# Placing the drains of woven projections behind attention half steps, in pieces, and spacing the three steps of a pair's gated rows

## The chip, the cores and the metric

One core of a Trainium2 chip runs the whole program. The metric is device time in microseconds (us), lower is better; a kernel's time is the median of its runs. Engines are named as in the profile: PE (TensorE matmuls), PEld (weight loads), DVE (VectorE), ACT (ScalarE), POOL (GpSimd) and SP (which issues the weight DMAs).

## What is computed

Two layers of a three-branch attention block, then one block of a gated recurrence with dilated attention and a feed-forward part, on 512 tokens of width 1024, all in float32. The change touches the first two layers alone. Cut to what matters:

```python
h = rms_norm(x, g_pre)
p = h @ w_in                       # q, k, v, gate of three branches
ya = diff_attention(qa, ka, va)    # 4 heads, two softmaxes subtracted
yb = stick_breaking_attention(qs, ks, vs)   # 8 heads
yc = forgetting_attention(qf, kf, vf, cum_log_f)  # 8 heads
y = concat([ya * silu(ga), yb * silu(gs), yc * silu(gf)]) @ w_out
x = x + rms_norm(y, g_post)
```

## The kernel before

Each float32 product is made of three matmuls on operands split into a rounded high part and a low part (`three`, L640 to L649). ScalarE writes the high part, VectorE the low part.

**Dense groups.** A projection is a group of blocks; a block holds 256 rows of one weight panel of 512 columns, comes by one DMA of 512 KB, is rounded by ACT (`high`, L899) and gets its low part from POOL (L627). A group's four output tiles lie in PSUM banks 0 to 3, tile j in bank j, for every group. So the first block of the next group (k = 0) waits, tile by tile, until tile j of the group before has been taken out of bank j (`product`, the wait on `earlier(("dense", gi, j))`). Taking it out is the **drain**: for q and k (`qk`) ACT writes the high parts (L1013 four copies for a q tile, L1016 two for a k tile) and DVE then the low parts (L1368, L1372) and frees the bank; for v of the second and third branch ACT writes the high part (L973) and DVE the low part (L1316) and frees the bank; for the gate `g` ACT alone applies Silu (L980), with a table load ahead and one behind (L1003); for the output projection `o` DVE copies or adds (L1331, L1334).

**Attention.** The three branches ("diff", "sb", "fox") run one after the other in each layer, each as 18 or 19 steps of two half steps (`("att", l, kind, n, part)`). In half step 0 of step n, PE makes the scores of unit n (L749 to L758, into banks 4 and 5) and transposes the first map of unit n-1 (L771, into bank 6); half step 1 transposes the second map into the same bank 6. ACT softens the scores (L1051, L1044, L1045) and copies the transposed map out (L1069, L1075); DVE takes maxima (L1424), scans (L1411, L1412) and the low part of the map (L1463), which frees bank 6. The unit's width falls from 512 to 128 keys in four steps and begins again. "diff" has its values (L788) and the norm of a row (L1080 to L1082 on ACT, L1481 on DVE) in half step 0, and nothing on PE in half step 1 but the transposition of a pair's finished rows (`heads_turn`, L823).

**Order.** `plan()` writes one list, STEPS, and every engine walks through it in that order; an engine takes its own part of each entry, strictly in turn. `weave` deals the dense blocks among the half steps, two tiles at a time (a half block, 12 matmuls): in each segment of half steps the blocks come evenly, and a drain stands directly behind its group's last half block, so ahead of the next half step:

```python
while rest and (seen < math.ceil(n * (i + 1) / (upto - at)) or rest[0][0] != "block"):
    seen += rest[0][0] == "block"
    out.append(rest.pop(0))
out.append(other)
```

**Gating a pair.** At the steps in HEADS_AT a pair of heads is finished in half step 1, all three parts in one place: DVE multiplies with the gate into `y_tmp` (L1510, or L1532 for "diff"), ACT rounds it (`heads`, L1107), DVE subtracts for the low part (L1513, L1536) and waits in between.

Of the kernel before, what the change touches and what calls it, by code (L numbers as in the profile page):

```python
# [41 lines left out]
HEADS_AT = {"diff": (10, 13, 16, 18), "sb": (11, 12, 14, 17), "fox": (13, 14, 15, 17), "dil": (8, 13, 17, 18)}  # L42
# [6 lines left out]
def plan():  # L49
# [3 lines left out]
    def dense(tag, rows, orient, **more):  # L53

        g = dict(tag=tag, n=rows // BC, orient=orient, index=len(groups), first=len(blocks), **more)
        groups.append(g)
        out = []
        for k in range(g["n"]):
            out.append(("block", len(blocks), len(groups) - 1, k, (0, 1, 2, 3)))
            blocks.append((len(groups) - 1, k))  # L60
        out.append(("drain", len(groups) - 1))
        return out

    def weave(segments, others):

        out, at = [], 0
        for dense_steps, upto in segments:
            rest = [half for st in dense_steps
                    for half in ([st[:4] + ((0, 1),), st[:4] + ((2, 3),)] if st[0] == "block" else [st])]
            n, seen = sum(st[0] == "block" for st in rest), 0  # L70
            for i, other in enumerate(others[at:upto]):
# [4 lines that stand above are left out]
            out += rest  # L76
            at = upto
        return out
# [19 lines left out]
    for l in range(DEPTH):  # L98
# [6 lines left out]
        for ki, kind in enumerate(KINDS):  # L105
# [26 lines left out]
    steps += weave(parts + [(first_mix[:2], len(lru))], lru) + first_mix[2:]  # L132
# [52 lines left out]
    for st in steps:  # L185
        if st[0] == "drain":
            g = groups[st[1]]
            for j in range(4):
# [91 lines left out]
def build(nc, x, wstream, w_ff, f_bias, lam_vec, subln, gains, post_gains, masks, ident_in, sel_in, rope1, positions,  # L280
# [255 lines left out]
    def values_before(gi):  # L536

        n = 0
        for st in STEPS:
            if st == ("drain", gi):  # L540
                return n
# [52 lines left out]
    with nc.Block() as block:  # L594
# [290 lines left out]
        def _(act):  # L885
# [63 lines left out]
            def drain(gi):  # L949
# [14 lines left out]
                for j in range(4):  # L964
# [198 lines left out]
            for st in STEPS:  # L1163
# [3 lines left out]
                elif st[0] == "drain":  # L1167
                    drain(st[1])
# [14 lines left out]
                elif st[0] == "att":  # L1183
# [16 lines left out]
                    else:  # L1200
# [5 lines left out]
                        if n in HEADS_AT[kind]:  # L1206
                            heads(l, kind, HEADS_AT[kind].index(n))
# [22 lines left out]
        def _(dve):  # L1230
# [75 lines left out]
            def drain(gi, tiles=range(4)):  # L1306
                g = GROUPS[gi]
                tag = g["tag"]
                if tag == "qk" and g["orient"] == "feat":
                    for j in range(4):  # L1310
                        qk_low(g, j, ("dense", gi, j))
# [193 lines left out]
            def gated(l, kind, p):  # L1505
# [5 lines left out]
                dve.wait_ge(s_gated, MARKS["gated", (l, kind, p)])  # L1511
# [5 lines left out]
            def heads(l, kind, p):  # L1517
# [11 lines left out]
                if p == 0:  # L1529
# [4 lines left out]
                dve.wait_ge(s_y_high, MARKS["y_high", (l, kind, p)])  # L1534
                dve.wait_ge(*drained(("Y", l, kind, p)))
                nc.vector.tensor_tensor(y_hl[:, p, 1, :], y_tmp[:, :], y_hl[:, p, 0, :].bitcast(f32), ALU.subtract)\  # L1536
                    .then_inc(s_y_low, 1)
                dve.wait_ge(s_y_low, MARKS["y_low", (l, kind, p)])
# [102 lines left out]
            for st in STEPS:  # L1641
                if st[0] == "drain":
                    if st[1] not in LAST:
                        drain(st[1])
# [15 lines left out]
                elif st[0] == "att":  # L1660
# [18 lines left out]
                    else:  # L1679
# [12 lines left out]
                        if n in HEADS_AT[kind]:  # L1692
# [115 lines left out]
```

## Time and profile before

| | us |
|---|---|
| median of 3 runs | 1999.86 (1999.07 to 2000.43) |
| the profiled execution | 1998.55 |
| its span, first to last instruction | 1996.7 |
| PE busy | 1897.4 |
| ACT busy | 906.2 |
| DVE busy | 778.3 |
| POOL busy | 661.8 |

The span is what the trace shows; the execution's own time has 1.85 us around it. In layer 0 the "diff" steps lie from 95 to about 206 us, "sb" from there to about 342, "fox" to about 478; layer 1 repeats them some 502 us later. Matmuls overlap, so the time of one matmul in the trace is longer than the distance from its start to the next one's.

### The profile page before, as it was taken

Reading aid. Unit: us, or ns where it says so; the run is one execution under the profiler, and the core shown is the slowest. Engines: PE = TensorE matmul, PEld = TensorE weight load, DVE = VectorE, ACT = ScalarE, POOL = GpSimd, SP = SyncE. Lnnn points to the kernel's source line nnn. Section 1 sums busy time; section 2 is a strip of 40 time slices with the busy share of each in tenths; the row PEclk is TensorE's granted clock in tenths of the full one; section 3 lists DMA queues with packets and bytes.
Section 4 is the critical chain, followed back from the end, with each engine's and each line's share of the span. In section 5 each row is a group of like instructions: output and inputs, shape, how many; then the busy total and the mean of one; then the engine's idle time right before and its main releaser. Section 6 shows DMA issues by size and latency. Waiting matters only on the chain.

```text
span 1996.7 us, 24926 instructions
## 1 busy us (share of the span) xinstructions
PE 1897.4 (95%) x9233; PEld 1546.8 (77%) x9239; DVE 778.3 (39%) x1346; ACT 906.2 (45%) x1775; POOL 661.8 (33%) x278
## 2 busy tenths in 40 slices
PE   8998999898999899989899999999999999999998
PEld 6887777676788777777676888888788878888886
DVE  3434655534543565544447672010350431111002
ACT  4555565543465556554353833233453353323222
POOL 2422333122242222322233444434103423444442
PEclk9998999999999899999999999999999999999999
DMA  4221212112322121211231222222102422222322
GB/s 153 85 74 43 74 65 74 53 43 106 116 85 66 51 72 66 74 53 43 104 138 65 95 95 95 86 94 89 60 1 75 142 78 97 95 95 95 99 101 85
DMA packets 44568, 163.74 MB, mean 82 GB/s; under 512 B 6192, under 2 KB 6448, under 8 KB 43824
## 3 DMA queue, kind: packets, MB, share of 16 engines
q1 hardware_dynamic: 42640, 148.65, 22.3%
q10 hardware_dynamic: 1824, 13.63, 1.8%
q8 instruction: 74, 1.21, 0.2%
q14 instruction: 30, 0.25, 0.0%
HBM read 155.97 MB, written 6.29 MB: 81 GB/s over the span
## 4 chain that ended last, share of the span: by engine, by line
PE 82%; DVE 9%; ACT 6%; issue 3%; DMA 0%; POOL 0%; DVEq 0%; ACTq 0%; POOLq 0%; SPq 0%
PE bank L644 12%; PE bank L646 12%; PE bank L645 12%; PE bank L647 10%; PE bank L649 10%; PE bank L648 10%; PE bank L771 2%; PE bank L788 2%; ACT q_dup L1013 2%; PE bank L749 1%; PE bank L747 1%; PE bank L750 1%; DVE y_tok L1398 1%; PE bank L735 1%; PE bank L708 1%
## 5 line engine op out<-in xcount | busy, mean ns | idle before, releaser
L627 POOL TENSOR_TENSOR w_hl<-w_raw,w_hl 128x1024 fp32r<-128x1024 f32 x274 | 661.6, 2419 | 1310.6 <-ACT w_hl L899 1310.0
L899 ACT ACTIVATE w_hl<-w_raw 128x1024 fp32r<-128x1024 f32 x274 | 287.6, 1058 | 343.7 <-DMA w_raw<-wstream 343.2
L644 PE MATMUL bank<-act_hl,w_hl 128*128 128x512 f32 x1056 | 428.4, 406 | 5.7 <-DVE q_low L1368 2.8
L646 PE MATMUL bank<-act_hl,w_hl 128*128 128x512 f32 x1056 | 415.4, 393 | 0.0
L645 PE MATMUL bank<-act_hl,w_hl 128*128 128x512 f32 x1056 | 415.1, 393 | 0.0
L647 PE MATMUL bank<-w_hl,act_hl 128*128 128x512 f32 x672 | 265.6, 395 | 6.1 <-DVE q_low L1368 4.0
L649 PE MATMUL bank<-w_hl,act_hl 128*128 128x512 f32 x672 | 262.3, 390 | 0.0
L648 PE MATMUL bank<-w_hl,act_hl 128*128 128x512 f32 x672 | 262.0, 390 | 0.0
L644 PEld LDWEIGHTS bank<-act_hl,w_hl 128*128 128x128 f32 x1056 | 201.1, 190 | 48.9 <-issue 5.7
L646 PEld LDWEIGHTS bank<-act_hl,w_hl 128*128 128x128 f32 x1056 | 200.2, 190 | 43.5
L645 PEld LDWEIGHTS bank<-act_hl,w_hl 128*128 128x128 f32 x1056 | 201.1, 190 | 40.3 <-issue 1.9
L647 PEld LDWEIGHTS bank<-w_hl,act_hl 128*128 128x128 f32 x672 | 126.3, 188 | 33.9 <-issue 4.9
L649 PEld LDWEIGHTS bank<-w_hl,act_hl 128*128 128x128 f32 x672 | 126.2, 188 | 26.7
L648 PEld LDWEIGHTS bank<-w_hl,act_hl 128*128 128x128 f32 x672 | 126.4, 188 | 24.9
L1069 ACT ACTIVATE pt_hl<-bank 128x512 fp32r<-128x512 f32 (+3 forms) x128 | 55.9, 437 | 177.8 <-PE bank L771 177.5
L1463 DVE TENSOR_TENSOR pt_hl<-bank,pt_hl 128x512 fp32r<-128x512 f32 (+3 forms) x128 | 62.6, 489 | 162.7 <-ACT pt_hl L1069 162.6
L771 PE MATMUL bank<-ident,probs 128*128 128x128 f32 x508 | 89.6, 279 | 29.7 <-DVE pt_hl L1463 29.7
L1424 DVE TENSOR_REDUCE nmax<-bank 128x1 f32<-128x512 f32 (+3 forms) x128 | 59.3, 488 | 89.9 <-PE bank L758 86.8
L771 PEld LDWEIGHTS bank<-ident,probs 128*128 128x128 f32 x508 | 59.3, 142 | 40.7 <-DVE pt_hl L1463 34.2
L1354 DVE TENSOR_TENSOR probs<-bank,probs 128x512 f32<-128x512 f32 x22 | 15.1, 688 | 186.7 <-PE bank L646 186.7
L1396 DVE TENSOR_TENSOR y_tok<-probs,rope 128x256 f32<-128x256 f32 x10 | 4.3, 426 | 196.0 <-ACT probs L969 196.0
L1051 ACT ACTIVATE probs<-bank,nmax 128x256 f32<-128x256 f32 (+3 forms) x144 | 73.2, 515 | 14.8 <-DVE nmax L1424 14.0
(232 smaller groups left out, 2839.7 us busy)
## 6 DMA issues: line engine op xcount, KB each, us to landing
w_raw<-wstream SPq DMA_DIRECT2D x274, 512.0 KB, 3.5
x_spill<-x_res ACTq DMA_DIRECT2D x2, 2048.0 KB, 7.0
x_res<-x_spill ACTq DMA_DIRECT2D x2, 2048.0 KB, 7.9
x_res<-x SPq DMA_DIRECT2D x4, 512.0 KB, 5.7
g_post<-post_gains ACTq DMA_DIRECT2D x4, 512.0 KB, 3.6
x_res<-x ACTq DMA_DIRECT2D x1, 2048.0 KB, 8.4
out<-x_res SPq DMA_DIRECT2D x4, 512.0 KB, 2.6
probs<-w_gates ACTq DMA_DIRECT2D x1, 1024.0 KB, 10.7
```

The lines of the kernel that those rows point to most:

```text
L627: nc.gpsimd.tensor_tensor(w_hl[:, slot, 1].rearrange("p c n -> p (c n)"), w_raw[:, slot, :], w_hl[:, slot, 0].rearrange("p c n -> p (c n)" ...
L644: pe.matmul(out_ap, wh, ah, start=start, stop=False)
L645: pe.matmul(out_ap, wh, al, start=False, stop=False)
L646: return pe.matmul(out_ap, wl, ah, start=False, stop=stop)
L647: pe.matmul(out_ap, ah, wh, start=start, stop=False)
L648: pe.matmul(out_ap, ah, wl, start=False, stop=False)
L649: return pe.matmul(out_ap, al, wh, start=False, stop=stop)
L771: tr = pe.transpose(to[:, kb * P:(kb + 1) * P], probs[:, p_slot(kind, n, a), kb * P:(kb + 1) * P], ident[:, :])
L899: nc.scalar.activation(w_hl[:, b % RING, 0].rearrange("p c n -> p (c n)"), w_raw[:, b % RING, :], ACT.Copy).then_inc(s_high_done, 1)
L1051: nc.scalar.activation(ps if in_bank else row, ps, ACT.Exp, bias=nmax[:, par, b:b + 1], accum_out=sums[:, par, a:a + 1])\
L1424: nc.vector.tensor_reduce(nmax[:, par, a:a + 1], ps[:, 0:nb * P], AX.X, ALU.max, negate=True)\
L1463: nc.vector.tensor_tensor(turned_part(1, a, i), ps.rearrange("p (k q) -> p k q", q=P), turned_part(0, a, i).bitcast(f32), ALU.subtract).th ...
```

## The change

Four things. (1) A drain is cut into pieces: `qk` into its four tiles, `o` into two pairs of tiles; `v` and `g` stay whole. (2) In the woven parts a piece no longer stands directly behind the half block that completes its tiles, but behind the attention half step that follows, one piece per half step; only where a next group's first half block needs a bank whose piece is still waiting, the pieces are put ahead of that half block, however many. (3) The segments are re-cut: the first segment of "sb" and "fox" ends at half step 12, not 15, and "fox" gates its first pair at step 12, not 13. (4) For pairs 0 to 2 of a branch, gating stays in half step 1 of its step, ACT's rounding moves to half step 0 of the next step, and DVE's low part to half step 1 of the next step; pair 3 keeps all three together. The second block's weave is kept as it was under the name `beside`, and "dil" keeps its order.

```diff
-HEADS_AT = {..., "fox": (13, 14, 15, 17), ...}
+HEADS_AT = {..., "fox": (12, 13, 15, 17), ...}
+    def halves(dense_steps):
+        out = []
+        for st in dense_steps:
+            if st[0] != "drain":
+                out += [(st[:4] + (tiles,), []) for tiles in ((0, 1), (2, 3))]
+                continue
+            tag = groups[st[1]]["tag"]
+            pieces = {"qk": [(0,), (1,), (2,), (3,)], "o": [(0, 1), (2, 3)]}.get(tag, [(0, 1, 2, 3)])
+            for tiles in pieces:
+                out[-1 if tiles[-1] > 1 else -2][1].append(st[:2] + (tiles,))
+        return out
     def weave(segments, others):
+        out, at, pending = [], 0, []
+        for dense_steps, upto in segments:
+            rest = halves(dense_steps)
+            n, seen = len(rest), 0
+            for i, other in enumerate(others[at:upto]):
+                while seen < math.ceil(n * (i + 1) / (upto - at)):
+                    block, drains = rest[seen]
+                    seen += 1
+                    while block[3] == 0 and any(set(st[2]) & set(block[4]) for st in pending):
+                        out.append(pending.pop(0))
+                    out.append(block)
+                    pending += drains
+                out.append(other)
+                if pending:
+                    out.append(pending.pop(0))
+            at = upto
+        return out + pending
...
-                parts = [(output(l, 0) + project("qk", l, 1, 1), 15), (project("g", l, 1), done)]
+                parts = [(output(l, 0) + project("qk", l, 1, 1), 12), (project("g", l, 1), done)]
...
-                parts = [(project("qk", l, 2, 1), 15), (project("g", l, 2), done)]
+                parts = [(project("qk", l, 2, 1), 12), (project("g", l, 2), done)]
...
+def high_at(kind, n, part):
+    at = HEADS_AT[kind]
+    if kind == "dil":
+        return [at.index(n)] if n in at and part == 1 else []
+    return [p for p in range(4) if (n, part) == ((at[p] + 1, 0) if p < 3 else (at[p], 1))]
+def low_at(kind, n, part):
+    at = HEADS_AT[kind]
+    return [p for p in range(4) if (n, part) == ((at[p] + 1, 1) if p < 3 else (at[p], 1))]
```

What this does to the order is seen at three places of layer 0; the line numbers of the changed kernel are higher by about 49, its lines are otherwise the same.

ACT in "diff", between the last gate block and the v projection of "sb" (step n = 4; the gate's drain reads banks 0 to 3). Before:

```order
L980 ACT_TABLE_LOAD
L980 ACTIVATE gate_63<-bank0 128x512
L980 ACTIVATE gate_63<-bank1 128x512
L980 ACTIVATE gate_63<-bank2 128x512
L980 ACTIVATE gate_63<-bank3 128x512
L1003 ACT_TABLE_LOAD
L1075 ACTIVATE probs_55<-bank6 128x128
L1051 ACTIVATE probs_55,sums_108<-bank4,nmax_109 128x512
L1051 ACTIVATE bank5,sums_108<-bank5,nmax_109 128x512
L1080 ACTIVATE y_sq_87,stat_107<-bank7 128x128
```

The same stretch of ACT in the changed kernel:

```order
L1124 ACTIVATE probs_55<-bank6 128x128
L1100 ACTIVATE probs_55,sums_108<-bank4,nmax_109 128x512
L1100 ACTIVATE bank5,sums_108<-bank5,nmax_109 128x512
L1129 ACTIVATE y_sq_87,stat_107<-bank7 128x128
L1130 ACTIVATE stat_107<-stat_107,eps_90 128x1
L1131 ACTIVATE stat_107<-stat_107 128x1
L1029 ACT_TABLE_LOAD
L1029 ACTIVATE gate_63<-bank0 128x512
L1029 ACTIVATE gate_63<-bank1 128x512
```

The gate's drain moved behind the whole half step (4, 0); on PE the same scores, transposition and values lie between the last gate block and the first v block as before.

DVE in "sb", steps 5 and 6, where the second q and k projection of the branch is drained (banks 0 and 2 hold q tiles, 1 and 3 k tiles) and the gate's first block follows on PE. Before:

```order
L1463 TENSOR_TENSOR pt_hl_56<-bank6,pt_hl_56 128x512
L1490 TENSOR_TENSOR y_raw_60<-bank7,y_raw_60 64x512
L1463 TENSOR_TENSOR pt_hl_56<-bank6,pt_hl_56 128x3x128
L1411 SCALAR_TENSOR_TENSOR bank4<-bank4,zero_89 128x256
L1412 TENSOR_TENSOR probs_55<-bank4,probs_55 128x255
L1411 SCALAR_TENSOR_TENSOR bank5<-bank5,zero_89 128x256
L1412 TENSOR_TENSOR probs_55<-bank5,probs_55 128x255
L1463 TENSOR_TENSOR pt_hl_56<-bank6,pt_hl_56 128x384
L1368 SCALAR_TENSOR_TENSOR q_low_67<-bank0,q_dup_64 64x512 x2
L1372 TENSOR_TENSOR k_hl_68<-bank1,k_hl_68 64x512 x2
L1368 SCALAR_TENSOR_TENSOR q_low_67<-bank2,q_dup_64 64x512 x2
L1372 TENSOR_TENSOR k_hl_68<-bank3,k_hl_68 64x512 x2
```

The same steps of DVE in the changed kernel:

```order
L1417 SCALAR_TENSOR_TENSOR q_low_67<-bank0,q_dup_64 64x512 x2
L1512 TENSOR_TENSOR pt_hl_56<-bank6,pt_hl_56 128x512
L1539 TENSOR_TENSOR y_raw_60<-bank7,y_raw_60 64x512
L1421 TENSOR_TENSOR k_hl_68<-bank1,k_hl_68 64x512 x2
L1512 TENSOR_TENSOR pt_hl_56<-bank6,pt_hl_56 128x3x128
L1460 SCALAR_TENSOR_TENSOR bank4<-bank4,zero_89 128x256
L1461 TENSOR_TENSOR probs_55<-bank4,probs_55 128x255
L1460 SCALAR_TENSOR_TENSOR bank5<-bank5,zero_89 128x256
L1461 TENSOR_TENSOR probs_55<-bank5,probs_55 128x255
L1417 SCALAR_TENSOR_TENSOR q_low_67<-bank2,q_dup_64 64x512 x2
L1421 TENSOR_TENSOR k_hl_68<-bank3,k_hl_68 64x512 x2
L1512 TENSOR_TENSOR pt_hl_56<-bank6,pt_hl_56 128x384
```

The projection itself ends a step and a half earlier; its tiles 0 and 1 are drained behind half steps (5, 0) and (5, 1), tiles 2 and 3 together behind (6, 0), with the gate's half block for tiles 2 and 3 next on PE.

DVE in "fox", the same projection of that branch, around steps 5 and 6. Before:

```order
L1444 RECIPROCAL rinv_fox_111<-sums_108 128x2
L1424 TENSOR_REDUCE nmax_109<-bank4 128x1
L1424 TENSOR_REDUCE nmax_109<-bank5 128x1
L1463 TENSOR_TENSOR pt_hl_56<-bank6,pt_hl_56 128x3x128
L1368 SCALAR_TENSOR_TENSOR q_low_67<-bank0,q_dup_64 64x512 x2
L1372 TENSOR_TENSOR k_hl_68<-bank1,k_hl_68 64x512 x2
L1368 SCALAR_TENSOR_TENSOR q_low_67<-bank2,q_dup_64 64x512 x2
L1372 TENSOR_TENSOR k_hl_68<-bank3,k_hl_68 64x512 x2
L1463 TENSOR_TENSOR pt_hl_56<-bank6,pt_hl_56 128x384
```

The same steps of DVE in "fox" in the changed kernel:

```order
L1417 SCALAR_TENSOR_TENSOR q_low_67<-bank0,q_dup_64 64x512 x2
L1539 TENSOR_TENSOR raw_fox_66<-bank7,raw_fox_66 64x512
L1473 TENSOR_REDUCE nmax_109<-bank4 128x1
L1473 TENSOR_REDUCE nmax_109<-bank5 128x1
L1512 TENSOR_TENSOR pt_hl_56<-bank6,pt_hl_56 128x4x128
L1421 TENSOR_TENSOR k_hl_68<-bank1,k_hl_68 64x512 x2
L1512 TENSOR_TENSOR pt_hl_56<-bank6,pt_hl_56 128x512
L1539 TENSOR_TENSOR raw_fox_66<-bank7,raw_fox_66 64x512
L1493 RECIPROCAL rinv_fox_111<-sums_108 128x2
L1417 SCALAR_TENSOR_TENSOR q_low_67<-bank2,q_dup_64 64x512 x2
L1473 TENSOR_REDUCE nmax_109<-bank4 128x1
L1473 TENSOR_REDUCE nmax_109<-bank5 128x1
```

The eight drain instructions that stood in one row ahead of a transposed map's low part (L1463) now stand one tile at a time, each behind that half step's L1463.

## Rows read from the trace of the kernel before

**Rows 1.** The page: busy time by engine, and the chain that ended last.

```profile
PE 1897.4 (95%) x9233; PEld 1546.8 (77%) x9239; DVE 778.3 (39%) x1346; ACT 906.2 (45%) x1775; POOL 661.8 (33%) x278
PE 82%; DVE 9%; ACT 6%; issue 3%; DMA 0%; POOL 0%; DVEq 0%; ACTq 0%; POOLq 0%; SPq 0%
```

**Rows 2.** Windows, layer 0: stretch, length, busy time by engine, PE's granted clock.

```profile
95.00:206.00 111.00, 101.28 (x526) 82.99 (x525) 50.42 (x129) 62.02 (x180) 28.62 (x12) 0.95 0.18 61
206.00:342.00 136.00, 131.58 (x661) 106.22 (x661) 82.55 (x135) 79.45 (x155) 45.56 (x19) 1.00 0.21 70
342.00:478.00 136.00, 118.62 (x618) 96.83 (x618) 61.43 (x123) 65.86 (x146) 28.60 (x12) 0.96 0.15 51
```

**Rows 3.** Waits of PE, 95 to 478 us: waited for, total, times, longest.

```profile
PE bank L771 <- DVE pt_hl L1463: 15.0, 10, 6.5
PE bank L823 <- DVE y_tok L1481: 5.6, 2, 3.4
PE bank L647 <- DVE q_low L1368: 4.2, 4, 1.6
...
PE bank L644 <- DVE q_low L1368: 1.4, 2, 0.9
...
PE bank L644 <- ACT gate L980: 0.6, 1, 0.6
```

**Rows 4.** Windows around two of PE's waits.

```profile
161.70:165.10 3.40, 3.40 (x12) 2.73 (x11) 1.44 (x2) 0.63 (x1) 0.00 (x0) 0.50 0.00 0
392.60:399.10 6.50, 0.01 (x1) 0.00 (x0) 5.52 (x10) 4.63 (x9) 0.00 (x0) 0.86 0.24 81
399.10:404.00 4.90, 4.88 (x13) 3.92 (x14) 1.55 (x5) 2.14 (x6) 1.78 (x1) 0.50 0.00 0
404.00:409.00 5.00, 5.00 (x27) 3.77 (x25) 1.08 (x3) 0.38 (x1) 0.59 (x1) 1.00 0.09 12
```

**Rows 5.** Groups by line, 95 to 478 us: ACT's drain work; count, busy us, mean ns.

```profile
L1013 ACT ACTIVATE q_dup<-bank 64x512 fp32r<-64x512 f32 x32 | 18.9, 591 | 0.4
...
L980 ACT ACTIVATE gate<-bank 128x512 f32<-128x512 f32 x12 | 6.3, 602 | 0.4 <-PE bank L646 0.4
...
L973 ACT ACTIVATE vhl<-bank 128x512 fp32r<-128x512 f32 x8 | 4.5, 594 | 5.5 <-PE bank L802 3.4 <-PE bank L649 2.1
...
L980 ACT ACT_TABLE_LOAD x3 | 3.8, 1283 | 0.1
```

**Rows 6.** The same for DVE.

```profile
L1368 DVE SCALAR_TENSOR_TENSOR q_low<-bank,q_dup 64x512 fp32r<-64x512 f32 x16 | 11.0, 688 | 11.3 <-ACT q_dup L1013 11.2
...
L1316 DVE TENSOR_TENSOR vhl<-bank,vhl 128x512 fp32r<-128x512 f32 x8 | 5.3, 689 | 5.1 <-ACT vhl L973 5.1
```

**Rows 7.** Timeline around step (4, 0) of "diff": start, length, instruction.

```profile
123.09 0.48 PE L647 MATMUL bank<-w_hl,act_hl 128*128 128x512 f32 x1
...
123.61 0.28 ACT L1075 ACTIVATE probs<-bank 128x128 f32<-128x128 f32 x1
...
125.84 0.20 ACT L1082 ACTIVATE stat<-stat 128x1 f32<-128x1 f32 x1
```

**Rows 8.** Timeline around step (9, 0) of "diff".

```profile
153.91 0.48 PE L644 MATMUL bank<-act_hl,w_hl 128*128 128x512 f32 x1
...
157.24 0.34 DVE L1481 TENSOR_SCALAR y_tok<-bank,stat 128x128 f32<-128x128 f32 x1
```

**Rows 9.** Timeline around half steps (5, 0) to (6, 0) of "sb".

```profile
247.46 0.51 ACT L1045 ACTIVATE bank<-bank 128x384 f32<-128x384 f32 x1
...
250.01 0.48 PE L644 MATMUL bank<-act_hl,w_hl 128*128 128x512 f32 x1
...
252.86 0.28 PE L749 MATMUL bank<-k_hl,q_dup 128*128 128x256 f32 x1
...
253.78 0.48 PE L644 MATMUL bank<-act_hl,w_hl 128*128 128x512 f32 x1
...
255.28 0.39 ACT L1045 ACTIVATE bank<-bank 128x256 f32<-128x256 f32 x1
```

More of the change, by code:

```diff
@@ L131, in plan @@
     first_mix = dense("mix", DC, "feat", m=0, which=0)
-    steps += weave(parts + [(first_mix[:2], len(lru))], lru) + first_mix[2:]
+    steps += beside(parts + [(first_mix[:2], len(lru))], lru) + first_mix[2:]
     steps += dense("mix", DC, "feat", m=1, which=0)
@@ L187, in plan @@
             g = groups[st[1]]
-            for j in range(4):
+            for j in st[2]:
                 take(("dense", st[1], j), j, signal=j < 3)
@@ L539, in values_before @@
         for st in STEPS:
-            if st == ("drain", gi):
+            if st[:2] == ("drain", gi):
                 return n
@@ L947, in forget, with drain @@
                 nc.scalar.activation(lam[:, 2:4], lam[:, 0:2], ACT.Exp).then_inc(s_lam_exp, 1)
-            def drain(gi):
+            def drain(gi, tiles):
                 g = GROUPS[gi]
@@ L963, in drain @@
                     act.wait_ge(s_y_low, MARKS["y_low", prev_kind(g["l"], g["kind"]) + (3,)])
-                for j in range(4):
+                for j in tiles:
                     act.wait_ge(*tile_full(gi, j))
@@ L1167, in _ @@
                 elif st[0] == "drain":
-                    drain(st[1])
+                    drain(st[1], st[2])
                     if st[1] + 1 in LAST:
@@ L1205, in _ @@
                                 y_half(l, kind, p, a)
-                        if n in HEADS_AT[kind]:
-                            heads(l, kind, HEADS_AT[kind].index(n))
+                    for p in high_at(kind, n, part):
+                        heads(l, kind, p)
                 elif st[0] == "spill":
@@ L1304, in forget, with drain @@
                 dve.wait_ge(s_ck_ready, l + 1)
-            def drain(gi, tiles=range(4)):
+            def drain(gi, tiles):
                 g = GROUPS[gi]
@@ L1309, in drain @@
                 if tag == "qk" and g["orient"] == "feat":
-                    for j in range(4):
+                    for j in tiles:
                         qk_low(g, j, ("dense", gi, j))
@@ L1510, in gated, with heads_low @@
                 nc.vector.tensor_tensor(y_tmp[:, :], raw_of(kind)[:, p, 1, :], gate[:, p, :], ALU.mult).then_inc(s_gated, 1)
-                dve.wait_ge(s_gated, MARKS["gated", (l, kind, p)])
+            def heads_low(l, kind, p):
+                if kind == "diff":
+                    dve.wait_ge(*drained(("Y", l, kind, p)))
+                else:
+                    dve.wait_ge(s_gated, MARKS["gated", (l, kind, p)])
                 dve.wait_ge(s_y_high, MARKS["y_high", (l, kind, p)])
@@ L1691, in _ @@
                                 widen(l, p)
-                        if n in HEADS_AT[kind]:
+                        if n in HEADS_AT[kind] and HEADS_AT[kind].index(n) == 3:
+                            heads(l, kind, 3)
+                        if kind != "dil":
+                            for p in low_at(kind, n, part):
+                                heads_low(l, kind, p)
+                        if n in HEADS_AT[kind][:3]:
                             heads(l, kind, HEADS_AT[kind].index(n))
```

12 lines of the change are left out of this document (4 added, 8 removed).

## The prediction, made before the changed kernel was run

> **What bounds the kernel now.** The page comes first: PE is busy 1897 of 1997 us and makes up 82% of the chain that ended last [rows 1]. So PE's idle time, some 99 us, and the time it runs at the lower clock are all that an order can win; what it adds to them is lost at once. The change lies in the attention of two layers, so I cut layer 0 into its three branches [rows 2]: PE idles 9.7 us in "diff" (111.0 less 101.3), 4.4 in "sb" and 17.4 in "fox". ACT and DVE are half to two thirds busy in each; they are late at places, not short of time. "sb" is nearly full: an order can hardly win there. The waits say where the 31 us go [rows 3]: 15.0 for the transposed map's low part, one of them 6.5 long; 5.6 for a row's norm in "diff", 3.4 and 2.2, which the change leaves alone, since no half block comes between; 5.6 in six waits for low parts of q (4.2 and 1.4), and 0.6 for a gate. Last, the clock [rows 4]: behind PE's 6.5 us wait the granted clock is 0.5 (1.2 GHz in place of 2.4) for 4.9 us of work, with 13 matmuls where the next 5.0 us have 27. So that wait cost about 2.5 us more. The 2.2 us wait at 159 was followed by 3.4 us at 0.5, about 1.7 us lost.
>
> **The mechanism.** A group's four tiles have one bank each, so PE cannot begin the next group's tile j before tile j's drain. Before, a drain stood ahead of the next half step's ACT and DVE work: that work was late, and with it the next transposition. Now the half step's work stands ahead and the drain is late. It is hidden only if PE has a half block between the half step and the first block that needs the bank. A half block takes 2.85 us (250.01 to 252.86 [rows 9]), a tile of it 1.4. A q tile's drain takes 4 x 0.591 on ACT and 2 x 0.688 on DVE, 3.74 us in a row; a k tile's, with copies of the same shape, 1.18 and 1.38 [rows 5, 6]. I set the moved pieces into the timeline of before, per layer.
>
> 1. *Gate of "diff".* It now stands behind all of ACT's half step (4, 0), which is 2.43 us long (123.61 to 126.04 [rows 7]) and can begin near 123.0, when PE has made the transposition. Then 1.28 of table load and 0.60 of Silu [rows 5]: bank 0 is free at 127.3. PE comes to the v block at 123.09 as before, and half step (4, 1) has nothing for it. **+4.2.** Here a rule speaks for more: the Trainium skill, ScalarE: Activation LUTs, section "What ACT_TABLE_LOAD costs", has a load of 1283 ns and a drain of the engine of some 1380 ns at each switch. The load agrees with the row; of an idle stretch ahead of it the row has 0.1 us in three loads, so I take 1.28 alone. By the page the three gates would cost 1.4 more each, 8 us in all, and the forecast would be 2064.
> 2. *v of "sb".* Its low part now stands behind DVE's half step (9, 0), which ends at 157.58 [rows 8]; one of 0.69 [rows 6] makes 158.27. PE wants bank 0 at 153.91. ACT's high part (0.59) is out by then. **+4.4.**
> 3. *q, k of "sb" into the first output projection.* Two tiles are drained a half step earlier. This place has half of the 4.2 us [rows 3]; I leave 0.5 of its 2.1. **-1.6.**
> 4. *Output projection, pieces of two.* They stand behind scans of DVE in half steps (1, 0) and (2, 0) with one half block to hide them. Nothing before shows it: 0 to 3.8 (a unit's scans and two operations of 0.69 against 2.85). I take **+2**.
> 5. *Second q, k of "sb" into the gate.* Tile 0's drain begins behind the softening of step 5, at 247.97, and ends 3.74 later at 251.7; PE is there at 250.01: 1.7. Then DVE has two operations of half step (5, 1), about 0.69 each, and the k pair, 1.38: tile 1 at 254.5, where PE is at 253.1: 1.4. Tiles 2 and 3 are put together behind (6, 0): ACT's softening ends at 255.67, 3.74 more is 259.4, and PE has nothing from 253.78 on: 5.6 [all rows 9]. 8.7 in place of 1.4: **+7.3.**
> 6. *Gate of "sb".* Step 10 is as wide as step 6: 255.67 plus 1.28 plus 0.60 is 257.55, against 253.78, less 0.3 for a transposition: 3.5 in place of 0.6. **+2.9.**
> 7. *q, k of "fox" into v.* Behind the softening ACT has a k and a q tile (1.18, 2.36), then DVE 1.38 and 1.38: 262.0, and PE's last tile ends at 263.4, against 259.5 for two half blocks without a wait. 3.9 for 2.1. **+1.8**, with ACT's rounding of a weight block between as a possible further 1.
> 8. *v of "fox".* It now stands behind pair 3's three gating steps. 0 (PE late itself) to 4; five operations of 0.6 to 0.7 less a half block: **+1.5.**
> 9. *Second q, k of "fox".* This is what the change is good at: eight DVE operations in one row made the 6.5. In pieces, each behind a half step's map, they hold no transposition back. But tiles 1 and 3 come behind the softening of steps 5 and 6 and have a tile (1.4) or little more as cover: I leave 1.4 and 2.1. **-3.0**, between -6.5 and 0.
> 10. *Borders in "fox".* Seven steps get no half block between their two transpositions, where they had one; three of these have other matmuls there. The nine smaller waits for the map are 8.5 us [rows 3], 0.94 each: 3.8, less about half for borders between steps that are covered now: **+2**, between -2 and +5.
> 11. *Gating spaced.* DVE no longer waits for ACT between product and low part. DVE's waits cost nothing by themselves; what counts are late maps at the end of "fox", some of the 8.5. **-1**, between -4 and 0.
>
> Sum of waits: +20.6 per layer. Clock: a new wait of 4 us and more in 1, 2 and 5 costs about 2.5 each, as the 6.5 did; 6 and 7, whose waits come in parts, 0 to 1.7, so 0.8 each; "fox" gets 1.7 back. +7.4. Together 28 per layer, **56 us** for two. The second block keeps its order: 0. No DMA or POOL operation is added; a weight block's rounding on ACT sits behind some drains later than now, hidden by the two blocks of lead that `high` has. Against the profiled execution's 1998.55 that is 2055; it was 1.3 under the median, so **2056**.
>
> **Rivals.**
> *The pieces hide as meant, and it is faster.* Place: the drains and "fox". If ACT and DVE reach each piece before PE reaches the bank, the waits for the map, q and the gate (15.0 + 5.6 + 0.6) and 2.5 of clock go: at most 23.7 per layer, 1952; with half of it 1976. It decides at whether PE's work between a half step and the next group is longer than ACT's and DVE's half step plus the piece. A rule is on its side: the Trainium skill, Perfetto Trace Analysis, section "Optimizing Scalar/DVE Operations", says that where Scalar and Vector aren't saturated but make bubbles on other engines, breaking work up may let it end sooner. That they aren't saturated [rows 2] agrees; but the gate and v drains aren't broken up, and in the order the first ACT and DVE work behind a PE half step isn't the piece. 1 in 10.
> *The waits come, but smaller.* A PE that came late to one place, or runs at the lower clock, finds the next drain done, and no further clock is lost: items 1, 2, 5 and 6 (18.8) less the gains (5.6) and less 2.5 of clock: 10.7 per layer, 2021. 15 in 100.
> *It doesn't do what it says.* Pieces forced ahead in pairs, whole gates, pair 3 as before: gains and losses are small and cancel, 2000. 5 in 100.
>
> **How the numbers follow.** The forecast has 70 in 100. Its upper end takes items 4, 8 and 10 at 3.8, 2.5 and 4.5, no gain in 9 and 11, and 10.9 of clock: 40.8 per layer, 2081. The low end is the second rival, 2021. Outside lie the faster rival, the one without effect and a few in 100 beyond: 2 in 10. A measurement here can tell about 0.2%, 4 us. Faster 0.10, same 0.05, slower 0.85.
>
> **What would show it.** Right: PE waits of about 4 us for the gate's Silu and for the low part of v in "diff", 5 to 6 us for q's low part ahead of the gate in "sb", a granted clock of 0.5 behind these; PE's idle time in "sb" three times the 4.4; no wait over 3 us for the map in "fox". Wrong: "sb" as full as it was, or waits in "diff" under 2 us; then PE comes later than I set it. If the waits are there and the clock stays at 1.0, only the clock term was wrong.

## The result, and the profile after

The changed kernel takes 2059.7 us (median of four runs, 2057.38 to 2062.42), the kernel before 1999.96: a ratio of 1.030, with a 95% interval of 1.0282 to 1.0318. It is 59.7 us slower; 2056 was forecast. The profiled execution took 2057.38 us, with a span of 2055.6. Lines of the code stand 49 further down than before (L1463 is L1512 now, L771 is L820, L980 is L1029, L1368 is L1417).

The page of the changed kernel, busy time by engine and the chain that ended last:

```profile
PE 1913.2 (93%) x9233; PEld 1555.7 (76%) x9239; DVE 780.0 (38%) x1346; ACT 902.7 (44%) x1775; POOL 661.9 (32%) x278
PE 82%; DVE 8%; ACT 6%; issue 3%; DMA 0%; POOL 0%; DVEq 0%; ACTq 0%; POOLq 0%; SPq 0%
```

The work is the same: the counts are those of [rows 1], and DVE and ACT are busy for as long as they were, within 4 us. PE has the same 9233 matmuls and is busy 16 us longer, which is the lower clock; the other 43 us of the longer span are idle time of PE.

Windows of layer 0 of the changed kernel, cut where PE has done about as many matmuls as in the three stretches of [rows 2] (526, 661 and 618):

```profile
95.00:213.00 118.00, 102.94 (x526) 84.66 (x525) 48.67 (x126) 60.97 (x179) 28.60 (x12) 0.93 0.17 55
213.00:372.00 159.00, 139.12 (x663) 110.83 (x662) 84.52 (x137) 80.34 (x158) 44.92 (x19) 0.95 0.19 62
372.00:508.00 136.00, 118.59 (x621) 96.32 (x620) 61.98 (x123) 65.15 (x146) 29.39 (x13) 0.97 0.15 51
```

Against [rows 2], stretch by stretch: "diff" is 7 us longer, "sb" 23, "fox" not at all. PE's idle time in them went from 9.7 to 15.1, from 4.4 to 19.9, and stayed at 17.4: +20.8 in the layer, where the working has +20.6. PE's busy time for about the same matmuls rose by 1.7, 7.5 and 0: +9.2, where it has +7.4. Twice 30.0 is the 60 us.

Waits of PE in layer 0 of the changed kernel, 95 to 505 us (waited for: total, times, longest):

```profile
PE bank L820 <- DVE pt_hl L1512: 10.1, 11, 2.5
PE bank L693 <- DVE q_low L1417: 7.0, 2, 5.4
PE bank L696 <- ACT gate L1029: 5.9, 2, 4.1
PE bank L693 <- DVE vhl L1365: 5.8, 2, 4.1
PE bank L872 <- DVE y_tok L1530: 5.6, 2, 3.4
PE bank L693 <- DVE k_hl L1421: 4.5, 3, 2.4
PE bank L696 <- DVE q_low L1417: 2.6, 3, 1.6
PE bank L696 <- DVE k_hl L1421: 2.4, 1, 2.4
PE bank L696 <- DVE y_acc L1380: 2.4, 1, 2.4
PE bank L693 <- ACT gate L1029: 2.0, 1, 2.0
PE bank L693 <- DVE y_acc L1380: 1.0, 1, 1.0
```

Beside [rows 3]: the wait of 6.5 us for the map in "fox" is gone, so that row fell from 15.0 to 10.1. The norm of y in "diff" is where it was (5.6). New are the drains: of gate (4.1, 2.0 and 1.8), of v (4.1 and 1.7), of k (up to 2.4), of the output projection's sum `y_acc` (2.4 and 1.0), and one of 5.4 for a q. The 1.8 stands where the gate of "fox" is drained ahead of the output projection (468.0), a place that the prediction does not name.

Two of these can be read step by step. ACT at the gate of "diff", in the timeline of the changed kernel:

```profile
123.78 0.28 ACT L1124 ACTIVATE probs<-bank 128x128 f32<-128x128 f32 x1 [4.52 <-PE bank L820]
...
126.02 0.20 ACT L1131 ACTIVATE stat<-stat 128x1 f32<-128x1 f32 x1
126.24 1.28 ACT L1029 ACT_TABLE_LOAD   x1
127.53 2.06 ACT L1029 ACTIVATE gate<-bank 128x512 f32<-128x512 f32 x4
```

ACT goes through its whole half step (123.78 to 126.22) before it turns to the drain, and PE, which was through with its own part at 124.2, waits until the first Silu ends, 4.1 us. The table load begins 0.02 us behind the operation ahead of it. The Trainium skill, ScalarE: Activation LUTs, section "What ACT_TABLE_LOAD costs", adds a drain of the engine of some 1380 ns to each load; the load of 1.28 agrees, and of a drain there is no room in this row. The 8 us that this drain would have added to the forecast were rightly left out.

The longest wait, where the gate of "sb" needs the banks of the second q, k (item 5), in the timeline of the changed kernel:

```profile
279.21 0.50 PE L820 MATMUL bank<-ident,probs 128*128 128x128 f32 x3
279.74 0.49 ACT L1118 ACTIVATE pt_hl<-bank 128x384 fp32r<-128x384 f32 x1 [3.62 <-PE bank L820]
...
280.96 0.40 ACT L1094 ACTIVATE bank<-bank 128x256 f32<-128x256 f32 x1
281.26 2.40 ACT L1062 ACTIVATE q_dup<-bank 64x512 fp32r<-64x512 f32 x4
...
283.69 1.39 DVE L1417 SCALAR_TENSOR_TENSOR q_low<-bank,q_dup 64x512 fp32r<-64x512 f32 x2 [0.66 <-ACT q_dup L1062]
285.11 1.39 DVE L1421 TENSOR_TENSOR k_hl<-bank,k_hl 64x512 fp32r<-64x512 f32 x2
285.13 0.79 PE L693 MATMUL bank<-act_hl,w_hl 128*128 128x512 f32 x1 [5.43 <-DVE q_low L1417]
```

Note ACT's idle time of 3.62 in the second row: the engine that drains was not short of time, it stood waiting for PE's transposition, because its program has the half step first. Then come the softening, four copies of q (2.40), two operations of DVE (1.39), and PE goes on within 0.05 us of their end. PE for its part waits for the drain and has nothing else to issue. Each engine waits for the other in turn.

Windows of the changed kernel behind that wait (PE's busy time and granted clock):

```profile
281.80:288.60 6.80, 3.47 (x8) 2.79 (x9) 3.95 (x7) 3.00 (x6) 0.00 (x0) 0.50 0.01 1
288.60:295.40 6.80, 6.80 (x37) 5.67 (x37) 1.84 (x5) 2.52 (x7) 2.38 (x1) 1.00 0.23 77
```

The clock is at 0.50 (1.2 GHz in place of 2.4) in the wait's second half and for the 3.5 us of work behind it, much as in [rows 4]. The same behind the two waits of 4.1 us in "diff", which end at 128.27 and 164.27, and behind two of 2.4 in "sb":

```profile
128.25:131.60 3.35, 3.33 (x8) 2.67 (x9) 0.00 (x0) 3.32 (x5) 0.00 (x0) 0.50 0.00 0
164.30:169.10 4.80, 4.80 (x12) 3.74 (x12) 1.61 (x3) 1.11 (x2) 2.38 (x1) 0.50 0.01 3
231.00:234.00 3.00, 2.98 (x7) 2.40 (x8) 0.56 (x1) 0.00 (x0) 0.49 (x1) 0.50 0.00 0
357.60:360.30 2.70, 2.70 (x7) 2.12 (x8) 1.30 (x2) 0.00 (x0) 0.00 (x0) 0.50 0.00 0
```

### The profile page after: what moved, and what is told of

Its sections match the earlier page's. It is cut to its first block, busy times and chain, and to the rows that moved or that the text cites. A ratio compares the mean times of both kernels' runs of the same rounds, so it can differ in the third digit from the quotient of the medians.

```text
span 2055.6 us, 24924 instructions
## 1 busy us (share of the span) xinstructions
PE 1913.2 (93%) x9233; PEld 1555.7 (76%) x9239; DVE 780.0 (38%) x1346; ACT 902.7 (44%) x1775; POOL 661.9 (32%) x278
## 4 chain that ended last, share of the span: by engine, by line
PE 82%; DVE 8%; ACT 6%; issue 3%; DMA 0%; POOL 0%; DVEq 0%; ACTq 0%; POOLq 0%; SPq 0%
PE bank L693 13%; PE bank L695 12%; PE bank L694 12%; PE bank L696 10%; PE bank L698 10%; PE bank L697 10%; PE bank L820 2%; PE bank L837 2%; PE bank L798 2%; PE bank L799 1%; ACT q_dup L1062 1%; PE bank L796 1%; ACT probs L1100 1%; DVE y_tok L1447 1%; PE bank L784 1%
## 5 line engine op out<-in xcount | busy, mean ns | idle before, releaser
L696 PEld LDWEIGHTS bank<-w_hl,act_hl 128*128 128x128 f32 x672 | 127.7, 190 | 49.0 <-issue 14.4
L698 PEld LDWEIGHTS bank<-w_hl,act_hl 128*128 128x128 f32 x672 | 127.6, 190 | 27.3
L697 PEld LDWEIGHTS bank<-w_hl,act_hl 128*128 128x128 f32 x672 | 127.8, 190 | 25.5
L1512 DVE TENSOR_TENSOR pt_hl<-bank,pt_hl 128x512 fp32r<-128x512 f32 (+3 forms) x128 | 62.7, 490 | 201.3 <-ACT pt_hl L1118 200.9
L820 PE MATMUL bank<-ident,probs 128*128 128x128 f32 x508 | 89.5, 279 | 20.6 <-DVE pt_hl L1512 20.6
L1124 ACT ACTIVATE probs<-bank 128x256 f32<-128x256 f32 (+2 forms) x64 | 26.6, 418 | 138.8 <-PE bank L820 111.1
L1403 DVE TENSOR_TENSOR probs<-bank,probs 128x512 f32<-128x512 f32 x22 | 15.1, 687 | 186.7 <-PE bank L695 186.7
L820 PEld LDWEIGHTS bank<-ident,probs 128*128 128x128 f32 x508 | 58.6, 142 | 30.6 <-DVE pt_hl L1512 25.3
```

Of the source, the lines that this page charges most:

```text
L696: pe.matmul(out_ap, ah, wh, start=start, stop=False)
L697: pe.matmul(out_ap, ah, wl, start=False, stop=False)
L698: return pe.matmul(out_ap, al, wh, start=False, stop=stop)
L820: tr = pe.transpose(to[:, kb * P:(kb + 1) * P], probs[:, p_slot(kind, n, a), kb * P:(kb + 1) * P], ident[:, :])
L1512: nc.vector.tensor_tensor(turned_part(1, a, i), ps.rearrange("p (k q) -> p k q", q=P), turned_part(0, a, i).bitcast(f32), ALU.subtract).th ...
```

## Experiments

Each was timed against the kernel before on the same chip, whose median there was 1998.8 us in the runs e1 to e4 and 1999.3 in e5 to e11. A run's label stands in its heading. The change has three parts that can be taken apart: the gating spaced, the first segment cut at 12 half steps in place of 15 (with the first gating of "fox" at 12), and the drains in pieces behind the half steps.

**The gating alone.** (e1_gating_only)

```
-            steps += weave(parts, attention(l, kind))
+            steps += beside(parts, attention(l, kind))
...
(and the cuts 15, 15 and 13 of the kernel before)
```

> The kernel before with one part of the change alone: ACT's gating of a pair's rows, its rounding and DVE's low part half a step apart each; all drains stay ahead of the half step, as before. Theory (the drains put behind the half steps cost the 60 us, the gating costs nothing): 1992 to 2000, since DVE's wait for ACT between the product and the low part goes, which item 11 puts at 0 to 4 us per layer and 1 at the likeliest; so 1998. Rival (the spaced gating is what delays the maps, or the high part that comes half a step later holds the output projection back): above 2004, with PE waits for the map's low part or a low part of y longer than before.

Measured: 1992.83 us, ratio 0.9972 (0.9962 to 0.9982). The gating is the one part that helps as it stands, 6 us for the two layers; item 11 had 2, and 8 at most. PE has no longer wait for a map or for a sum of y than before, but for one map of 2.3 us in place of 1.9.

**Gate and v drains ahead again.** (e2_gate_v_ahead)

```
-                    pending += drains
+                    out += [d for d in drains if groups[d[1]]["tag"] in ("g", "v")]
+                    pending += [d for d in drains if groups[d[1]]["tag"] not in ("g", "v")]
```

> The changed kernel with the drains of gate and v groups put back directly behind their last half block, ahead of the next half step, as before; the pieces of q, k and the output projection stay behind the half steps. Theory (items 1, 2, 6, 8: a late drain keeps PE off its bank): the waits of 4.1 and 4.1 us in diff, 2.0 (and part of 1.2) in sb and 1.7 in fox go, 11.9 us per layer, and some 2.5 of clock behind each of the first two, 4 to 5 per layer; 2059.7 less 24 to 40: 2020 to 2036, likeliest 2026. Rival (it is the denser packing of blocks in the first 12 steps, or DVE and ACT being late everywhere, and a drain put ahead only moves the wait to the next transposition): 2045 or more, the waits then standing at the transposition instead.

Measured: 2027.88 us, ratio 1.0149 (1.0132 to 1.0166): some 31 us come back, inside the theory's range. In the trace both waits of 4.1 us in "diff" and the 1.7 for v of "fox" are gone. The other two gates' waits moved: gate of "sb" stands as a wait of 3.3 us at the transposition now, in place of 1.2 there and 2.0 at the bank, and gate of "fox" as one of 2.4 there, in place of 0.9 there and 1.8 at the bank. So late drains of gate and v cost what was worked out in "diff", and with the cut at 12 the gates of "sb" and "fox" stand badly on either side of the half step.

**The old cuts with late pieces.** (e3_old_cuts)

```
-HEADS_AT = {..., "fox": (12, 13, 15, 17), ...}
+HEADS_AT = {..., "fox": (13, 14, 15, 17), ...}
...
-                parts = [(output(l, 0) + project("qk", l, 1, 1), 12), (project("g", l, 1), done)]
+                parts = [(output(l, 0) + project("qk", l, 1, 1), 15), (project("g", l, 1), done)]
...
-                parts = [(project("qk", l, 2, 1), 12), (project("g", l, 2), done)]
+                parts = [(project("qk", l, 2, 1), 15), (project("g", l, 2), done)]
```

> The changed kernel with the cuts as before: the first segment of sb and fox reaches over 15 half steps in place of 12, fox's first gating step is 13 in place of 12; the pieces stay behind the half steps. Theory (the place of the piece decides, not the cut): waits of about 4 us stay in diff, which the cut doesn't touch; in sb the gate's first block stands closer behind the last q, k drain or not at all further off, so a wait of 4 to 6 us for a low part of q stays; 2035 to 2060, likeliest 2050. Rival (12 half steps instead of 15 pack the blocks of the first segment too densely, and that makes the waits): about 2005 to 2020, with the waits in sb under 2 us.

Measured: 2039.66 us, ratio 1.021 (1.0193 to 1.0227). The range held, but a third of the loss goes with the cuts, more than the likeliest 2050 allowed, and the wait for q ahead of the gate was 1.5 at the longest, not 4 to 6.

**The cuts alone.** (e8_cuts_alone) The kernel before with these three numbers as in the change, and nothing else.

> The kernel before with the cuts of the change alone: the first segment of sb and of fox over 12 half steps in place of 15, fox's first gating step 12 in place of 13; drains whole and ahead of the half step, gating as before. The changed kernel with the old cuts was 20 us faster (e3_old_cuts), so the cuts are worth something. Theory (a cut costs by where it puts a late piece, behind the wide softenings of steps 5 and 6, and next to nothing by itself): 1996 to 2004. Rival (blocks packed more densely into 12 half steps leave borders bare between later steps and bring the drain nearer to the blocks ahead of it): 2008 to 2020.

Measured: 2009.79 us, ratio 1.0056 (1.0041 to 1.007). The theory fell: with whole drains ahead of the half step, the cut costs 10.5 us by itself. A wait of PE that it added, 3.3 us at the gate of "sb", in ACT's timeline of this kernel:

```profile
292.96 0.60 ACT L1069 ACTIVATE pt_hl<-bank 128x512 fp32r<-128x512 f32 x1 [1.35 <-PE bank L771]
293.58 0.59 ACT L1091 ACTIVATE y_raw<-bank 64x512 f32<-64x512 f32 x1
294.20 1.28 ACT L980 ACT_TABLE_LOAD   x1
295.49 2.06 ACT L980 ACTIVATE gate<-bank 128x512 f32<-128x512 f32 x4
297.57 1.28 ACT L1003 ACT_TABLE_LOAD   x1
298.87 0.49 ACT L1069 ACTIVATE pt_hl<-bank 128x384 fp32r<-128x384 f32 x1
```

PE had the next transposition ready at 296.69 and stands 3.31 us for its map. Eight half blocks over ten half steps are through a half step earlier than over seven, so the gate's drain comes ahead of step (10, 0) and not behind it; the drain with a table load to and one back holds ACT for 4.6 us.

PE's waits at the places of the prediction in the four kernels of this square, in us, layer 0, from their traces (old cuts 15, new cuts 12; the kernels with late pieces have the gating spaced too):

```
place (item)                      ahead, 15  ahead, 12  behind, 15  behind, 12
                                  (before)   (e8)       (e3)        (the change)
gate of diff (1)                     0          0          4.1         4.1
v of sb (2)                          0          0          4.1         4.1
output projection in sb (4)          0          1.0        1.9         3.4
second q, k of sb (5)                1.4        3.6        3.9         8.3
gate of sb (6)                       0.6        3.3        2.6         3.2
q, k of fox (7)                      2.0        2.1        4.0         4.4
v of fox (8)                         0          0          1.7         1.7
second q, k of fox (9)               6.5        4.2        2.9         3.3
gate of fox (no item)                1.3        2.4        2.1         2.7
sum                                 11.8       16.6       27.3        35.2
time, us                         1999       2009.8     2039.7      2059.7
```

The row of the gate of "fox" takes in the map's wait beside the drain. The map's wait of 1.2 us at a border of "fox" that the cut leaves bare (379.3 in e8, 401.6 in the change) is item 10's and stands in no row. In e8's 4.2 for the second q, k of "fox" it is a sum of y that comes late in place of a map, behind the same eight operations of DVE. At the second q, k of "sb" each part alone adds 2.2 and 2.5, and both together 6.9. At the gate of "sb" either part alone makes nearly the whole wait: the cut 3.3, the late drain 2.6.

**Small pieces, but ahead.** (e4_small_early)

```
-                    pending += drains
+                    out += drains
...
(and the cuts 15, 15 and 13 of the kernel before)
```

> The changed kernel's small pieces with the cuts as before, but each piece stands directly behind the half block that fills its banks, ahead of the next half step: tiles 0 and 1 of q, k behind half block (0, 1), tiles 2 and 3 behind (2, 3), the output projection in pairs, gate and v whole; the gating is spaced as in the change. Theory (splitting a drain helps where it cuts a long row of DVE work ahead of a map, and lateness alone costs): PE's new waits for gate, v and q are gone, the wait of 6.5 us for the map in fox is about halved with its 3 us of lower clock: 1982 to 1996, likeliest 1990, faster than before. Rival (the 6.5 us wait has another cause than the drain's row, or small pieces cost by themselves, with their own waits and queue entries): 1998 or more, up to 2010.

Measured: 1998.59 us, ratio 0.9998 (0.9988 to 1.0008). The rival holds. Waits of PE in layer 0 of this kernel, 95 to 480 us:

```profile
PE bank L820 <- DVE pt_hl L1512: 16.6, 12, 3.4
PE bank L872 <- DVE y_tok L1530: 5.6, 2, 3.4
PE bank L837 <- DVE y_tmp L1587: 4.7, 1, 4.7
```

None is for q, k or v any more, but the map's row is longer than in [rows 3]: the 6.5 us in "fox" became 3.35 and 3.4, and pieces ahead of a half step at the end of "diff" hold PE's product with the values (L837, L788 before) back by 4.7, where it was 0.8: DVE frees its bank behind four operations of the drain. Cutting a drain in two shared the wait out; it took none away, and with the 6 us of the gating in this kernel it cost as much as that brought.

**One late drain alone.** (e7_one_late_drain) In the kernel before, the whole drain of v of "sb" is put behind half step (9, 0) of "diff":

```
+                    st = rest.pop(0)
+                    (behind if late(st) else out).append(st)
                 out.append(other)
+                out += behind
```

> The kernel before with one step moved in each layer: the whole drain of sb's v group stands behind half step (9, 0) of diff in place of ahead of it (item 2 alone). Theory (a late drain makes PE wait for its bank, and a wait of this length also costs clock): a wait of 4.1 to 4.4 us for the low part of v, with 1.5 to 2.5 of clock behind it, so 5.6 to 6.9 per layer, 2010 to 2013 where the kernel before has 1999 to 2000. Rival 1 (the wait alone, no clock): 2007 to 2008. Rival 2 (PE finds the next wait, for y's rows in diff, shorter by as much): 1999 to 2003.

Measured: 2006.88 us, ratio 1.004 (1.0025 to 1.0055), 7.6 us or 3.8 per layer. Waits of PE in "diff" of layer 0, 95 to 211 us:

```profile
PE bank L830 <- DVE y_tok L1488: 5.6, 2, 3.4
PE bank L651 <- DVE vhl L1323: 4.1, 1, 4.1
```

The wait of 4.1 us is there as in the change, and over the two layers the time grew by no more than its length: nearest to rival 1, 0.1 us under its range. Windows of this kernel, the first from the last microsecond of that wait (153.5 to 157.7), the second with the 2.2 us wait for y's norm at 165.31:

```profile
156.80:163.70 6.90, 6.05 (x16) 4.82 (x17) 2.50 (x5) 1.99 (x4) 2.36 (x1) 0.51 0.01 2
163.70:170.60 6.90, 4.67 (x30) 3.96 (x30) 3.71 (x9) 2.79 (x10) 0.00 (x0) 1.00 0.00 0
```

The new wait has 6.9 us at half clock, and the 2.2 us wait behind it has none, where before it had 3.4 (161.7 to 165.1 [rows 4]). Over "diff" of both layers the granted clock is at 0.5 for 20.5 us, here as before, but it is 13.7 in layer 0 and 6.8 in layer 1, where it was 10.2 in each. Between the wait at 127.1 and the one for a q at 202.2 (times of the kernel before) PE needs 5.5 us more in layer 0 and 3.2 more in layer 1. So the clock's price isn't fixed to a wait: a new one can take over what another had cost, and that this one cost none holds for the sum of two layers that differ.

**Late pieces where there is cover.** (e5_fox_qk_late) On the kernel with the gating alone, single tiles of the second q, k of "fox" go behind the half steps, all else whole and ahead:

```
+        return g["tag"] == "qk" and (g["ki"], g["m"]) == (2, 1)
...
+            pieces = [(0,), (1,), (2,), (3,)] if late(st[1]) else [(0, 1, 2, 3)]
...
+                    out += [d for d in drains if not late(d[1])]
+                    pending += [d for d in drains if late(d[1])]
```

> The kernel of e1_gating_only with one group's drain alone in single tiles behind the half steps: the second q, k of fox, as in item 9; cuts as before, all other drains whole and ahead. Theory (item 9: eight DVE operations in one row held one map back by 6.5 us, and pieces behind each half step's map hold none back): the row of 6.5 us goes for waits of some 3 us in all, 3 to 3.5 us of waits per layer and half of the 6.8 us at the lower clock, 1.7; 1992.8 less 8 to 11, so 1983, and faster than the kernel before by 0.6 to 0.9%. Rival (the wait only moves, as it did in e4_small_early where 6.5 became 3.35 and 3.4): 1991 to 1995.

Measured: 1985.13 us, ratio 0.9933 (0.992 to 0.9945): faster than the kernel before and 2 us above the theory's 1983; the rival, 1991 and more, falls. Then the first q, k of "sb" as well, `in ((1, 0), (2, 1))` (e6_and_sb_qk_late):

> e5_fox_qk_late with the first q, k of sb, which is drained during the last half steps of diff, in single tiles behind the half steps too (item 3). Theory (item 3: two of the tiles are drained a half step earlier, and the output projection's first block finds its banks free): 2.1 us of wait per layer become 0.6 as in the changed kernel, and the 3.4 us at the lower clock at 203 may go; 3 to 6 us under e5_fox_qk_late, 1978 to 1981. Rival (the early pieces hold a transposition of diff back, as the 4.7 us wait in e4_small_early): 5 to 9 us above e5_fox_qk_late.

Measured: 1981.41 us, ratio 0.9917 (0.9904 to 0.993), the fastest of all. The 3.7 us to the run before lie within the two intervals, so that step isn't settled by the times; its wait is (2.7 to 0.6 us in each layer). Waits of PE in layer 0 of this kernel, 95 to 470 us:

```profile
PE bank L826 <- DVE pt_hl L1518: 9.5, 11, 2.2
PE bank L878 <- DVE y_tok L1536: 5.6, 2, 3.4
PE bank L702 <- DVE q_low L1423: 2.7, 3, 1.6
```

The map's row is 9.5 for 15.0, with none over 2.2 us, and nothing new came in but 0.5 us for a k. Both groups have three to five half steps between the half block that fills a bank and the next block that needs it. The second q, k of "sb" has one half step for tiles 2 and 3, with the gate's first block right behind.

**Is it the size of a piece?** (e9_late_pairs) The same with pairs of tiles, `[(0, 1), (2, 3)]`:

> e6_and_sb_qk_late with its two groups drained in pairs of tiles in place of single tiles: tiles 0 and 1 behind the half step after half block (0, 1), tiles 2 and 3 behind the next. Theory (what counts is that a half step's map stands ahead of the drain, and that PE has half steps left before it needs the banks; the size of a piece matters less): within 5 us of e6_and_sb_qk_late, 1979 to 1987, since a pair's four DVE operations, 2.75 us, hold the next map back by about as long as PE has a half block for. Rival (the smallness is what helps: a pair is half of the row that made 6.5 us): a wait of 3 us and more for the map comes back in fox, as in e4_small_early, 1988 to 1995.

Measured: 1985.61 us, ratio 0.9934 (0.9921 to 0.9948): 4 us over single tiles, with overlapping intervals. A wait of 3.1 us for the map did come back in "fox", as the rival has it, while the waits for q at 203 went; the time is the theory's. Where a drain stands is worth more than its size.

**The same without the spaced gating.** (e10_no_gating) The kernel with two late groups (rounding, wait and low part in one half step again):

> e6_and_sb_qk_late with the gating as in the kernel before: ACT's rounding, its wait and DVE's low part in the same half step. Theory (item 11: the spaced gating takes waits for the map away at the end of fox, whatever stands ahead; e1_gating_only was 6 us under the kernel before): 4 to 8 us above e6_and_sb_qk_late, 1985 to 1989. Rival (the gain was one of the clock alone, that shifted with the rest, and goes when the order ahead is another): 1979 to 1983, the same as e6_and_sb_qk_late.

Measured: 1988.2 us, ratio 0.9945 (0.9931 to 0.9959), 6.8 us over the kernel with it. The gating's 6 to 7 us hold in two different orders.

**A later cut.** (e11_cut_16) 16 in place of 15 in both segments of the kernel with two late groups:

> e6_and_sb_qk_late with the first segment of sb and fox over 16 half steps in place of 15. e8_cuts_alone showed 12 in place of 15 to cost 10 us, mostly at two places: the gate's drain of sb comes ahead of the wide softening of step 10, and later borders of fox stay bare. Theory (a cut counts by which half step it puts each drain ahead of, not by a trend): the gate's drain of sb stays behind (10, 0), so no gain to speak of there, and the second q, k drain of sb moves by half a step, ahead of step 7's second half; 1978 to 1988. Rival (the later the cut the better, 3.3 us for each half step): 1975 to 1978.

Measured: 2007.17 us, ratio 1.0043 (1.0029 to 1.0056). Both views missed, by 19 us and more. Waits of PE in layer 0, 95 to 485 us:

```profile
PE bank L826 <- DVE pt_hl L1518: 13.9, 14, 2.7
PE bank L878 <- DVE y_tok L1536: 5.6, 2, 3.4
PE bank L804 <- DVE k_hl L1427: 4.1, 2, 2.2
PE bank L699 <- DVE q_low L1423: 2.0, 1, 2.0
```

Over 16 half steps the eight half blocks of "fox" fall between steps, each ahead of (n, 0), and none between the two halves of a step, where PE makes the transposition and waits for its map: four waits of 0.9 to 1.4 us for the map stand in a row between 365 and 384, where the kernel with 15 has two, of 0.5 and 0.4, there. And at two places the scores of the next unit wait for a k of the drain ahead of them (2.2 and 1.9). It isn't a trend in the cut: one half step later cost 26 us here, and three earlier cost 10.5 with all drains ahead and some 20 with all of them behind. Three earlier were not run in this kernel.

## Why the prediction came out

The direction and the mechanism stood: every wait that it named is in the trace, and one late drain alone brings its wait of 4.1 us. The size came out in part by luck. The layer's idle time is +20.8 for +20.6 (the eleven terms as printed add to 20.5, and those of the upper end to 40.7), but a place without a term cost 1.8, the gate of "fox", and small waits that no item counts fell by 1.7; and the clock's errors by stage cancel in part. The sign for "sb", three times the 4.4 of idle time, was under its own items, which make 18.4; 19.9 was measured. By its items:

- **1, 2 and 3** were 4.1, 4.1 and -1.6 for 4.2, 4.4 and -1.6. **5** was 6.9 for 7.3; in its three parts 1.6, 1.3 and 5.4 stand for the worked-out 1.7, 1.4 and 5.6. Setting moved pieces into the timeline of before, instruction by instruction, gave waits to 0.4 us.
- **7 and 8** were 2.4 and 1.7 for 1.8 and 1.5.
- **4** was mis-sized: 3.4 for 2, near the upper bound of 3.8. More than half of it (1.9) comes of the late pieces alone, 1.0 of the cut alone.
- **6** was 2.6 for 2.9, but the reason given is not the only one. The prediction charged it to the drain's place behind the half step, and with the old cut that place does make 2.6 us in all; but with the new cut and the drain ahead of the half step the wait is as long (3.3), since the cut brings the drain to the wide step 10.
- **9** was -3.2 for -3.0. **10 and 11** are the map's other waits: 10.1 less the 1.2 counted under 6, against 15.0 less 6.5, so +0.4 for +2 and -1. The gating alone took 1.3 per layer from the map's waits (29.7 us in the whole trace before, 27.1 in its own), but 3 in time, for the 1 of item 11; of the 5.8 us by which its whole trace is shorter 3.0 are PE's busy time, so half of the gain is not in waits.
- **The clock** was mis-sized and misplaced: +9.2 for +7.4, and by stage 1.7, 7.5 and 0 for about 5, 4.1 and -1.7. In "diff" both new waits have their stretch at 0.5, but the 2.2 us wait for y's norm has lost the one that it had before. In "sb", which ran at 1.00 before [rows 2], four waits, of 2.0 to 5.4 us, brought 17 us at the half clock.

What the prediction left out is that the cuts matter by themselves. It gave them no term; 10.5 us are theirs alone, and some 20 of the 60 go if they are undone with the pieces kept. Its items have that money in them because they were worked out with the new order as it stands.

The rival on the other side was right on a part: with two of a layer's twelve woven drains moved, and the gating, the same idea is 0.8% faster than before; without the gating it is 0.6% (1988.2). The rule beside it (the Trainium skill, Perfetto Trace Analysis, section "Optimizing Scalar/DVE Operations") is that where Scalar and Vector aren't saturated but make bubbles on other engines, breaking up instructions may let work end sooner. No instruction is broken up here, the counts are equal; what is cut is the row in which they stand. Against the gating alone (1992.8), small pieces ahead of the half steps cost 6 us, pairs or single tiles behind them in one or two covered groups gave 7 to 11, and late drains everywhere cost 47 with the old cuts and 67 with the new.

## What to carry to other kernels

On in-order engines that feed each other, ask of each piece of work that is moved back who waits for its bank and who reads what it writes, and how much work that engine has before it gets there. With three to five half steps from the half block that fills a bank to the block that needs it, the late drains of two groups brought time; with one or two PE stood in nearly every place, up to 5.4 us, and a half step that has nothing for PE is no cover (4.1 us in "diff"). Move such drains group by group, each by its own cover, and not all by one rule. A number that spreads blocks over steps sets which half step each drain lands beside; try its neighbours: 12 lost 10.5 us to 15 in the kernel before, and 16 lost 26 to it in the fastest one.

## What the runs showed of the hardware

The clock that is granted behind a wait isn't set by the order of instructions alone. The two fastest kernels have the same order of instructions up to the last half steps of "diff", and the same wait of 3.4 us for y's norm; these are the windows of the wait and of what follows, first of the kernel with only "fox" late:

```profile
178.70:182.10 3.40, 0.02 (x1) 0.00 (x0) 1.62 (x5) 2.31 (x9) 0.00 (x0) 1.00 0.31 123
182.10:188.90 6.80, 6.76 (x48) 6.10 (x49) 3.95 (x11) 4.18 (x14) 1.28 (x1) 1.00 0.01 2
```

and of the kernel with the first q, k of "sb" late too:

```profile
176.00:179.40 3.40, 0.01 (x1) 0.00 (x0) 1.62 (x5) 2.31 (x9) 0.00 (x0) 0.90 0.30 123
179.40:186.20 6.80, 6.77 (x28) 6.13 (x29) 3.48 (x9) 3.38 (x11) 0.00 (x0) 0.55 0.01 2
```

PE is idle for the same 3.4 us and then busy without a break; in one it does 48 matmuls in 6.8 us at a clock of 1.00, in the other 28 at 0.55. That is some 3 us in one place between two executions of the same order, so a clock term of a few microseconds can't be read from one profile, nor forecast from one.
